# Hybrid backbone on one core: condition rows, shift row and SSD outputs of the stage ahead of the experts placed and ordered anew

### Which function is being tuned?

```python
m_l = _ada(cond_lat, ada_w[i], ada_b[i])            # six rows of 1024: m_l[0] .. m_l[5]
mix_l = concatenate([fourier, s5_l, gla_l, ssd_l])
x_lat = x_lat + m_l[2] * (mix_l @ w_out[i])
h_l = _modulate(_rmsnorm(x_lat, norm_ffn_g[i]), m_l[3], m_l[4])   # m_l[3] shift, m_l[4] scale
f_l = moe_ffn(h_l, router_w[i], router_b[i], exp_w_gu[i], exp_b_gu[i], exp_w_dn[i], exp_b_dn[i])
x_lat = x_lat + m_l[5] * f_l
return _rmsnorm(x_lat, final_g)

# moe_ffn: top 4 of 32 experts per token, gates = softmax of their logits
gu = xb @ w_gu[e] + b_gu[e]
act = (up + 1.0) * gate * sigmoid(1.702 * gate)     # gate, up: clamped halves of gu
y = act @ w_dn[e] + b_dn[e]
# SSD, per direction and head of 64
y = einsum('bntsh,bnshp->bnthp', scores, xdt) + einsum('bnthd,bnhdp->bnthp', cm * exp(cum), s_enter)
```

### What was edited?

- The order of loads: row 5's four blocks of `ada` come behind three of the four `wout` blocks, and the last `wout` block comes last. TensorE makes row 5 behind SSD's root `yss`, and its transpose behind the products for `h2TM`.
- The shift row is no longer spread by TensorE into two banks: GpSimd writes it to DRAM and reads it back broadcast to 128 partitions. `cB` comes behind `oy`.
- The first block of the output projection comes behind SSD's transposes.
- SSD's outputs `oy` go through the two heads of a pair in turn, which write to the two halves of the partitions.
- A slot whose last read fills a bank is released by that bank's count; `both`, in which TensorE waited for its own result, is gone.
- The bias of the down projection is spread over three places of the item table's making. Its operands take 128 partitions with zeros instead of 32.
- ScalarE evaluates one element of a function ahead of four places (`warm`), and the gates' exponential comes ahead of the scaling of `h2TM`.
- SyncE waits for `mixers_done` first and loads the first expert's slots 4 to 11 ahead of 0 to 3.

```diff
...
 WIN_ORDER = (W_U, W_X, W_BC, W_MISC, W_QK, W_V, W_R, W_Z, W_FOUR)
-STREAM = ([("ada", b) for b in range(8)] + [("win", b) for b in WIN_ORDER] + [("ada", b) for b in range(8, 24)]
-          + [("wout", b) for b in range(4)])
+STREAM = ([("ada", b) for b in range(8)] + [("win", b) for b in WIN_ORDER] + [("ada", b) for b in range(8, 20)]
+          + [("wout", b) for b in range(3)] + [("ada", b) for b in range(20, 24)] + [("wout", 3)])
 AT = {s: n for n, s in enumerate(STREAM)}
 NAHEAD = NSLOT - FR
 SLOT_OF = [FR + n if n < NAHEAD else (n - NAHEAD) % FR for n in range(len(STREAM))]
 BEFORE = [[m for m in range(n) if SLOT_OF[m] == SLOT_OF[n]] for n in range(len(STREAM))]
+LAST_BANK = {("ada", 4 * i + 3): f"ar{i}" for i in range(6)}
+LAST_BANK.update({("win", W_U): "u1", ("win", W_X): "x1", ("win", W_BC): "C", ("win", W_MISC): "misc", ("win", W_QK): "k",
+                  ("win", W_V): "v1", ("win", W_R): "r", ("win", W_Z): "z", ("win", W_FOUR): "four"})
+COUNTED = [s for s in STREAM if s not in LAST_BANK and s != ("wout", 3)]
+NCOUNTED = len(COUNTED)
...
-    + [("shB0", "act"), ("shB1", "act"), ("cB", "dve")]
+       ("og1", "dve"), ("gss", "act"), ("ar4", "act"), ("at4", "dve"), ("glu", "act")]
     + [(f"rT{i}", "dve") for i in range(3)] + [(f"xt{i}", "dve") for i in range(4)]
     + [("decl", "act")] + [(f"rb{i}", "dve") for i in range(4)] + [(f"bc{i}", "dve") for i in range(2)]
-    + [(f"sds{n}", "dve") for n in range(NCK - 1)] + [("oy", "dve"), ("yss", "act")]
-    + [("lgs", "act"), ("lg", "dve"), ("pos", "dve"), ("pgT", "dve"), ("cnt", "dve"), ("start", "dve"), ("it0", "dve"),
+    + [(f"sds{n}", "dve") for n in range(NCK - 1)] + [("oy", "dve"), ("cB", "dve"), ("yss", "act"), ("ar5", "act")]
+    + [("lgs", "act"), ("lg", "dve"), ("at5", "dve"), ("pos", "dve"), ("pgT", "dve"), ("cnt", "dve"), ("start", "dve"), ("it0", "dve"),
        ("ids", "dve")]
 )
...
         kqsb = ext[:, 1280:1792].rearrange("p (d g c) -> p d g c", d=2, g=NG)
-        ada_sb = [hbuf[:, 1024 + 256 * i:1280 + 256 * i] for i in range(2)] + [ext[:, 256:512]] * 4
...
+        ada_sb = [hbuf[:, 1024 + 256 * i:1280 + 256 * i] for i in range(2)] + [ext[:, 256:512]] * 3 + [proj[:, 512:768]]
...
         xsq = proj[:, 4096:6144].rearrange("p (k t) -> p k t", k=KT)
-        bgu = hbuf[0:2 * NE, 0:1024].rearrange("p (h n) -> p h n", h=2)
-        bdn = hbuf[2 * NE:3 * NE, 2048:3072]
+        bgu = hbuf[0:2 * NE, 2048:3072].rearrange("p (h n) -> p h n", h=2)
+        bdn = hbuf[:, 2048:3072]
         gfin = hbuf[:, 3072:4096]
...
         zsum = epart(2)
-        posgT = epart(512)[2 * NE:3 * NE, :]
-        posT, gatT = posgT[:, 0:256], posgT[:, 256:512]
+        posg_full = epart(512)
+        posgT = posg_full[2 * NE:3 * NE, :]
+        posT, gatT = posgT[:, 0:256], posg_full[:, 256:512]
         Em, Eb, Et = epart(NI), epart(NI), epart(NI)
...
         A1_COL, DT_COL = 1280, 2080
-        NSTREAM = len(STREAM)
+        def wait_read(eng, n):
+            what = STREAM[n]
+            if what in LAST_BANK:
+                ring.wait_filled(eng, LAST_BANK[what])
+            elif what == ("wout", 3):
+                eng.wait_ge(S("wo_full"), KT // 2)
+            else:
+                eng.wait_ge(slot_read, COUNTED.index(what) + 1)
         def sview(n):
...
-            for c in range(0, NSLOT, 2):
+            sp.wait_ge(S("mixers_done"), 1)
+            for c in list(range(FR, NSLOT, 2)) + list(range(0, FR, 2)):
                 if c < FR:
-                    sp.wait_ge(slot_read, max(LAST_USE[c:min(c + 2, FR)]) + 1)
-                if c < FR <= c + 1 or c == FR:
-                    sp.wait_ge(S("mixers_done"), 1)
+                    for n in LAST_USE[c:c + 2]:
+                        wait_read(sp, n)
                 dst, src = chunk(0, c)
                 sp.dma_start(dst, src).then_inc(loaded[c], 16)
...
+            ring.wait_emptied(pool, "at3")
+            pool.wait_ge(S("XC_ready"), 1)
+            pool.dma_start(shift_dram.rearrange("(k p) -> p k", p=P), mod[:, 24:32, 0],
+                           allow_slow_non_contiguous=True).then_inc(S("shift_stored"), 16)
+            pool.wait_ge(S("shift_stored"), 16)
+            pool.dma_start(shB, shift_dram.unsqueeze(0).to_broadcast([P, D])).then_inc(S("shift_in"), 16)
+            pool.wait_ge(S("mixers_done"), 1)
+            pool.memset(bdn[3 * NE:, :], 0.0).then_inc(S("rows_cleared"), 1)
+            pool.wait_ge(S("rows_cleared"), 1)
             pool.wait_ge(S("ms_ready"), 1)
             pool.tensor_tensor(r2, ms, neghalf.to_broadcast([P, 2]), ALU.pow).then_inc(S("r2_ready"), 1)
+            pool.wait_ge(S("shift_in"), 16)
             for a in range(2):
                 pool.wait_ge(S("z_scaled"), 2 * (a + 1))
...
+            def warm(function):
+                nc.scalar.activation(warmed, eps_col, function)
             def root(name, dst, scale):
...
             link(nc.scalar.activation(tR[ROW0:, :], tR[ROW0:, :], ACT.Ln, bias=1.0), "dt_log")
+            warm(ACT.Exp)
...
+            warm(ACT.Sqrt)
             root("gss", grs.rearrange("p a t -> p (a t)"), 1.0 / 64)
...
             ring.wait_filled(act, "glu")
             ring.mark_emptied(nc.scalar.activation(fin5[2], bank("glu").rearrange("p (a t) -> p a t", a=2),
                                                    ACT.Sigmoid), "glu", "act")
-            ring.wait_filled(act, "at4")
-            copy_out("ar5", ada_sb[5], bank("ar5")[:, 0:256])
-            for i in range(2):
-                copy_out(f"shB{i}", shB[:, 512 * i:512 * (i + 1)], bank(f"shB{i}"))
...
+            warm(ACT.Sqrt)
             act.wait_ge(S("yz_ready"), 1)
             link(nc.scalar.activation(fin5[1], fin5[0], ACT.Square), "ysq_ready")
             root("yss", fin5[2][:, 0, :], 1.0 / 256)
+            copy_out("ar5", ada_sb[5], bank("ar5")[:, 0:256])
...
+            warm(ACT.Exp)
+            act.wait_ge(S("lmax_ready"), 1)
+            for a in range(2):
+                ins = nc.scalar.activation(gate[:, a, :], lg[:, a, :], ACT.Exp, bias=nmax[:, a:a + 1])
+            link(ins, "gate_exp")
             act.wait_ge(S("r2_ready"), 1)
             act.wait_ge(S("z_full"), 1)
             for i in range(4):
                 a, h = divmod(i, 2)
                 nc.scalar.activation(h2TM[:, a, 512 * h:512 * (h + 1)], psum[:, 4 + i, :], ACT.Identity,
                                      scale=r2[:, a:a + 1]).then_inc(S("z_scaled"), 1)
-            act.wait_ge(S("lmax_ready"), 1)
-            for a in range(2):
-                ins = nc.scalar.activation(gate[:, a, :], lg[:, a, :], ACT.Exp, bias=nmax[:, a:a + 1])
-            link(ins, "gate_exp")
...
             ring.wait_emptied(dve, "glu")
             mul(mixT[:, 2:4, :], y5, g5).then_inc(S("s5_done"), 1)
-            mod_out(5, 6)
...
             link(mul(rwg, rw, g2.unsqueeze(2).to_broadcast([P, KT, NE])), "rwg_ready")
-            ring.wait_filled(dve, "cB")
...
             link(mul(sy, sy, ssl), "yz_ready")
+            ring.wait_filled(dve, "cB")
+            emptied(add(cB, bank("cB")[:, 0:NE], rbias), "cB")
             ring.wait_emptied(dve, "yss")
...
             v.memset(Em, 0.0)
+            v.memset(posg_full, 0.0)
             v.memset(ey, 0.0).then_inc(S("y_ready"), 1)
...
+            mod_out(5, 6)
...
-            def both(ins):
-                ring.mark_filled(ins)
-                pe.wait_ge(filled, ring.done["pe"])
-                pe.sem_inc(slot_read, 1)
...
                         ins.then_inc(slot_read, 1)
-                both(ins)
+                ring.mark_filled(ins)
...
-            ada_rows(5)
-            ada_turn(5)
             def wo_part(b_, o):
                 n = AT[("wout", b_)]
...
                 ins.then_inc(slot_read, 1)
-            ring.wait_emptied(pe, "at5")
-            pe.wait_ge(S("router_in"), 32)
-            def shift(k):
-                return mod[:, 24 + k, 0:1].to_broadcast([P, P])
-            for i in range(2):
-                b = start(f"shB{i}")
-                for j in range(4):
-                    ins = mm(b[:, P * j:P * (j + 1)], shift(4 * i + j), ident, start=True, stop=True)
-                ring.mark_filled(ins)
-            b = start("cB")
-            for k in range(KT):
-                ins = mm(b[:, 0:NE], shift(k), rw[:, k, :], start=(k == 0), stop=(k == KT - 1))
-            ring.mark_filled(ins)
-            for name in ring.names[FOUR_FROM - 8:FOUR_FROM]:
-                ring.wait_emptied(pe, name)
-            ring.wait_emptied(pe, "fW")
-            wo_block(0)
...
                 ring.mark_filled(ins)
+            for name in ring.names[FOUR_FROM - 8:FOUR_FROM]:
+                ring.wait_emptied(pe, name)
+            ring.wait_emptied(pe, "fW")
+            wo_block(0)
...
             b = start("oy")
-            for h in range(4):
-                q0, o0 = 64 * (h % 2), NLAT * (h // 2)
-                hs = slice(64 * h, 64 * h + 64)
+            for vt in range(2):
```

(87 more changed lines are left out.)

### What did one profiled run look like?

One profiled execution on the slowest core, in us unless ns is written; L12 is line 12 of the kernel. 1 busy time (PEld: TensorE's weight loads), 2 busy tenths in 40 slices (PEclk: granted clock), 3 DMA queues, 4 the chain that ended last, 5 costly groups with the idle time before them and its releaser, 6 DMA issues.

```text
span 1280.6 us, 16639 instructions
## 1 busy us (share of the span) xinstructions
PE 1172.0 (92%) x6601; PEld 515.3 (40%) x6602; DVE 346.7 (27%) x788; ACT 208.6 (16%) x314; POOL 48.6 (4%) x79
## 2 busy tenths in 40 slices
PE   4899988976999999999999999999999999999996
PEld 3466855754333333333333333333333333333332
DVE  1898943733111121111111121111121111111113
ACT  2222423211011111111111111111111111111111
POOL 1224010001000000000000000000000000000000
PEclk8899998976899999999999999999999999999999
DMA  9738586019699999999999959999999999999993
GB/s 368 213 86 109 155 308 263 1 39 385 276 427 429 430 427 429 428 428 429 428 428 429 427 241 429 430 427 428 429 428 429 428 428 429 428 428 429 428 428 133
DMA packets 52491, 452.80 MB, mean 354 GB/s; under 512 B 9316, under 2 KB 18066, under 8 KB 27762
## 3 DMA queue, kind: packets, MB, share of 16 engines
q1 hardware_dynamic: 47712, 445.76, 83.7%
q0 software_dynamic: 2512, 4.97, 2.6%
q10 hardware_dynamic: 2242, 1.73, 0.5%
HBM read 450.11 MB, written 2.33 MB: 353 GB/s over the span
## 4 chain that ended last, share of the span: by engine, by line
PE 48%; DMA 44%; DVE 5%; issue 1%; ACT 1%; SPq 0%; DVEq 0%; POOLq 0%; POOL 0%; ACTq 0%; PEldq 0%
DMA arena<-in_exp_w_gu_dram 42%; PE psum L2107 19%; PE psum L2131 7%; PE psum L1626 6%; PE psum L1557 3%; PE psum L1858 2%; DMA arena<-in_ada_w_dram 2%; PE psum L1590 1%; PE psum L2078 1%; PE psum L1721 1%; PE psum L2065 1%; DVE small L1526 1%; DVE small L1529 1%; DVE small L1522 1%; DVE small L1523 1%
## 5 line engine op out<-in xcount | busy, mean ns | idle before, releaser
L2107 PE MATMUL psum<-arena,small 128*64 128x512 f32 x2112 | 470.2, 597 | 36.6 <-DMA arena<-in_exp_w_gu_dram 36.6
L2107 PEld LDWEIGHTS psum<-arena,small 128*64 128x64 f32 x2112 | 145.3, 137 | 360.0 <-issue 282.4
L2131 PE MATMUL psum<-arena,small 128*64 128x512 f32 x1056 | 233.9, 595 | 0.0
L1522 DVE TENSOR_SCALAR small<-psum 128x512 f32<-128x512 f32 x33 | 22.8, 691 | 459.3 <-PE psum L2107 459.3
L2131 PEld LDWEIGHTS psum<-arena,small 128*64 128x64 f32 x1056 | 72.9, 137 | 142.8 <-issue 142.8
L902 ACT ACTIVATE small<-small 128x512 f32<-128x512 f32 x33 | 20.8, 630 | 508.9 <-DVE small L1522 508.9
L1496 DVE TENSOR_SCALAR small<-psum,ext 128x256 f32<-128x256 f32 x34 | 16.5, 484 | 284.8 <-PE psum L2071 284.8
L1626 PE MATMUL psum<-hbuf,arena 128*128 128x256 f32 (+1 forms) x240 | 79.3, 489 | 2.1 <-DVE hbuf L1020 1.2
L2078 PE MATMUL psum<-small 64*128 64x256 f32 x544 | 76.9, 402 | 1.3 <-DVE small L945 1.3
L2049 PE MATMUL psum<-proj,ext 128*64 128x512 f32 x272 | 65.9, 606 | 1.7 <-DVE ext L1484 1.7
L910 ACT COPY small<-psum 128x512 f32<-128x512 f32 x33 | 19.4, 586 | 263.5 <-PE psum L2131 263.5
(11 more groups left out here) (356 smaller groups left out, 829.9 us busy)
## 6 DMA issues: line engine op xcount, KB each, us to landing
arena<-in_exp_w_gu_dram SPq DMA_DIRECT2D x128, 2048.0 KB, 23.4
arena<-in_exp_w_dn_dram SPq DMA_DIRECT2D x64, 2048.0 KB, 21.7
arena<-in_ada_w_dram SPq DMA_DIRECT2D x24, 1024.0 KB, 10.0
arena<-in_w_in_dram SPq DMA_DIRECT2D x8, 1024.0 KB, 12.5
arena<-in_w_out_dram SPq DMA_DIRECT2D x4, 1024.0 KB, 9.3
arena<-s_lags POOLq DMA_DIRECT2D x16, 128.0 KB, 10.3
const<-const_dram SPq DMA_DIRECT2D x1, 1982.5 KB, 18.8
proj<-in_ctx_dram SPq DMA_DIRECT2D x2, 512.0 KB, 4.7
```

Of the source, the lines that this page charges most:

```text
L1522: v.tensor_scalar(eg2, gu[:, :, :, 0], LIMIT, None, ALU.min).then_inc(S("gclip_ready"), 1)
L2107: ins = mm(psum[q, b_, :], hg[:, c % 4, c // 4, :], slot(c)[:, 1024 * h + 512 * b_:1024 * h + 512 * (b_ + 1)], start=False, stop=(c == KT ...
L2131: ins = mm(psum[q, 3, :], aT[:, j % 4, j // 4, :], slot(8 + c)[:, 1024 * a + 512 * h:1024 * a + 512 * (h + 1)], start=(j == 0), stop=(j == ...
```

### How fast was the old version?

| what | before |
|---|---|
| median of 3 runs | 1283.0 us |
| the profiled execution's own time | 1282.43 us |
| its span | 1280.6 us |
| PE busy | 1172.0 us (92%) |
| DVE busy | 346.7 us (27%) |
| ACT busy | 208.6 us (16%) |
| mean granted TensorE clock | 0.969 |
| bytes moved | 452.80 MB, mean 354 GB/s |

### Faster or slower?

Faster: a run takes 2.8% less time than it did.

The changed kernel took 1248.57 us, the median of 4 runs from 1244.38 to 1249.85 us, beside 1283.31 us for the kernel before: a ratio of 0.972, with a 95% interval of 0.9683 to 0.9756. The profiled execution took 1249.85 us with a span of 1248.0 us, at a mean granted clock of 0.983. The forecast was 1260 us with a range of 1252 to 1269 us, so the direction was right and the gain larger than the range allowed.

What follows compares the result with a forecast made beforehand. The chain of waits through TensorE and VectorE ahead of the expert loop, and expert weights within it, were taken to bound the kernel. Gains 11.5 + 3 + 1.3 - 1 + 2.5 + 4 + 2.5 = 23.8 us gave 1260 us, range 1252 to 1269.

Steps and rivals of the forecast that it cites:

- the bias: Ahead of the expert loop: the down projection's bias, 7.12 us at half clock, goes into VectorE's shorter waits; 4 us gained.
- the stages up to the GLA outputs: From the start to the GLA outputs: drains behind the projection blocks and one more table load on the mixers' chain, 2.5 us gained.
- the loop keeps its length: Expert loop: all 12 slots full when it begins, so its length stays and the end moves with its start.
- the place of row 5: Ahead of SSD's transposes: row 5's weights and transpose, the shift row's broadcast and the router's constant leave; 11.5 of 20 us counted.
- the order of the SSD outputs: SSD outputs: with heads in turn 5.5 us is expected where they took 8.6; a gain of 3 us.
- what the late last output block costs: Behind the SSD outputs: row 5 and the last output block, whose slot waits for row 5's first read, give back about 1 us.
- the table load: SSD's root: one table load of 1.28 us leaves it, counted as 1.3 us gained.
- the gates: Router: the gates' exponential no longer waits behind the scaling and its own table load of 1.28 us; 2.5 us gained.

### Why the gain was larger than predicted

The prediction was 1260 us and the kernel took 1248.6 us, after 1283.3 us. The parts of the chain that it named did leave it, but two terms of its sum were too small: the bias (6.6 us instead of 4), where it priced the operands' width at nothing, and the stages up to the GLA outputs (6.0 us instead of 2.5).

**The main cause.** SSD's part of the chain was freed from the sixth condition row's (row 5's) weights, the shift row's spreading and the router's constant, which gave 12.9 us of the 32.8 us by which the loop starts earlier. With these and the first output block put back, the changed kernel took 1262.2 us instead of 1248.6, and the stretch from the GLA outputs to SSD's decays took 40.7 us instead of 27.0 to 28.5 (41.4 before). Row 5 alone put back gave 1257.1 us and 37.4 us. By the traces the two costs add: without the spreading and the constant the way from row 5's end to the decays was 5.8 us shorter (11.3 against 17.1 us), and these products take 5.6 us. The spreading and the constant were not put back alone.

**Right: the loop keeps its length.** The prediction had all slots full when the loop starts, so that the end moves with the start. From the first expert product to the end it is 955.4 us before and 955.5 us after, and the start came 32.8 us earlier.

**Nearly right: the place of row 5.** Forecast 11.5 us, since VectorE would be free for SSD's transposes only some 5 us behind the gate's product. The trace shows 12.9 us with VectorE's reciprocal of 3.36 us and what follows it on the chain. Three other traces with this code show 14.4 us: there the clock stood at 1.00, and the products ahead of the first output block took 1.20 us instead of 2.18 and that block 6.93 instead of 7.50.

**Right in size: the order of the SSD outputs.** Forecast 3 us. With the order alone put back to head by head, they took 8.60 us, at a mean clock of 0.80; with heads in turn 5.56 us in four traces, at 0.69 or 0.70, and 6.59 us in one more, at 0.57. The 3.95 us of the changed kernel's trace has 1.6 us from a granted clock of 1.00 instead of 0.69.

**Wrong: the bias, forecast at 4 us.** The stretch that holds it, from the position products to the loop, lost 6.6 us, and the forecast named only the lesser cause. Moving the bias into VectorE's waits is worth 1.95 us: with it in one piece behind the gather again, but wide (over 128 partitions), the stretch took 20.8 us instead of 18.8, and the time was no different (1246.9 us). The other 4.6 us come from the operands' width, which the prediction priced at nothing. With the bias in one piece and narrow, over 32 partitions, the stretch took 25.4 us and the kernel 1254.1 us. Its 16 products take 7.12 us at the half level of 1.2 GHz when narrow; when wide, 3.99 us, at a mean of 0.90 of 2.4 GHz. That is 3.1 of the 4.6 us; the other 1.5 us are the products between the bias and the loop, at 0.50 and at 1.00.

**Wrong: the stages up to the GLA outputs, forecast at 2.5 us.** The forecast had this for the drains, in which TensorE waited for its own result, and for one table load. The lead there is 6.0 us, the largest part of the missing 9. In the chain before, nine gaps of 0.29 to 0.32 us (2.6 us in all) stood behind projection blocks, two more of 0.29 us behind condition rows, and one of 0.97 us in other products. Putting TensorE's waits back alone cost 1.6 us of the projection's 4.6 us; it left out the counting up behind each wait. If that costs the difference of 0.29 to 0.04 us at each of the eight places inside the projection, it makes 2.0 us, and with the 0.97 us the 4.6 us are full; this is an estimate from these gaps, and no run put the counting up back. The start of the projection gave 0.4 us, and the part behind it about 1 (0.2 to 1.4 over the other traces), from which a table load of 1.28 us has gone. Of the 6.0 us, then, 1.6 are shown by a run; the causes of the other 4.4 stay open.

**Wrong in its parts, near in sum: what the late last output block costs.** The forecast had 1 us for it and 1.3 us gained by the table load, 0.3 together. From the SSD outputs to that block it took 2.2 us more than before. Its slot becomes free only with row 5's first read, and TensorE stood 3.8 us for its weights behind row 5, and 2.4 to 3.0 us in four other traces. Part comes back: with row 5 there, the way from that block to the router's sums took 11.2 us in those four traces (12.9 in the changed kernel's own), without it 13.4 to 13.7 us in the three that lack it. From the SSD outputs to the router's sums it is thus 23.7 us in the changed kernel's own trace, against 22.1 before, but 20.7 to 21.2 us in the four others: a loss of 1.6 us in one trace and a gain of 0.9 to 1.4 in four. Part of the difference is the clock: that block's first 16 products took 5.38 us at 0.68 in the one and 3.69 us in the four. With row 5 in its old place and the table load gone it took 21.4 us in both traces.

**Missed: SSD's decays at a higher clock.** 1.7 us. The 16 products for them take 3.56 us at a clock of 1.00 instead of 5.24 at 0.67; with row 5, spreading, constant and first output block back they took 5.24 us again, and with row 5 alone back 3.56. In both traces with 5.24 us, the kernel before among them, TensorE had stood 0.45 us for VectorE ahead of the decays, where now the first output block is; that this is the reason was not tested.

**Near the forecast, not tested alone: the gates, 2.5 us.** The stretch from the router's sums to the position products lost 2.7 us. In the chain before, the scaling of 2.42 us and a table load of 1.28 us stood there, and both are gone from it; VectorE's product of the gates waits in both kernels, 1.69 us before and 2.35 us now.

Of the 9.0 us that the sum lacked in the changed kernel's own trace, then, about 3.5 lie in the first stages, 2.6 in the bias, 1.7 and 1.7 in SSD's decays and outputs by the clock, 1.4 in the place of row 5 and 0.7 in the router, against 2.5 us that the last output block took away. The stretches from the GLA outputs to the router's sums go by the clock of one trace: in all other traces of the same code the place of row 5 gives more and the SSD outputs less. The single elements of a function evaluated early, the gates' exponential and the new order of the first expert's loads were not undone alone.

### What carries over to other kernels?

Price each stretch ahead of a loop at the clock that its own rows will have, and look at what the engine does just ahead of it: here the clock stayed at half through 10 us behind narrow operands, and zeros over the other 96 partitions gave 4.6 us back. A load that is put late in a ring of slots waits for the reader ahead of it in its slot, so follow that reader's place too (3.8 us here). When several small moves are made together, undo each one and compare stretches of the traces; the time of a run alone could not tell moves of 2 us apart.

### What did the runs show of the hardware?

With TensorE busy throughout, the granted clock differed by the operands' width. Behind the same gather of 3.68 us at 0.50, products over 128 partitions had 0.90 in their window, and products over 32 partitions 0.50, as did the 3 us behind them up to the loop. This is one trace of each, and the kernel before, also narrow, agrees with the second. The Trainium skill, page "TensorE: Matmul & The Clock Gate", section "What's actually happening", says that the default state is throttled and activity releases the throttle, by how busy the engine has been, with two levels, 1.2 and 2.4 GHz. The two levels agree with the trace (7.12 us narrow, 3.99 us wide with the rise in it); but equal busy time did not give equal clock here, and there the measurement decides.

VectorE's product of two SBUF operands of 128x64 took 2.35 us, although a like product of the gates ahead of it took 0.23. It started 0.07 us behind the first of two GpSimd additions that together took 4.63 us. The timeline of the changed kernel:

```profile
270.63 4.63 POOL L660 TENSOR_TENSOR proj<-proj,conv 128x1024 f32<-128x1024 f32 x2 [4.12 <-ACT proj L917]
270.70 2.35 DVE L975 TENSOR_TENSOR ext<-ext 128x64 f32<-128x64 f32 x1
```

The product ended about when the first addition did. The Trainium skill, page "SBUF — State Buffer", section "SBUF: two separate sides", says that VectorE and GpSimd share a pair of ports as an exclusive lock, for a VectorE operation with two SBUF inputs against a GpSimd one that reads SBUF, and that the one that comes second blocks for the whole instruction. The trace agrees, with 2.35 us for one addition's half of 4.63. So does the kernel before, where the same product started inside the additions' 4.64 us (294.05 to 298.69 us), at 297.08 us, and ended at 298.77 us. No run here moved the additions away, so this wait was seen and not tested.
